# The peer_v half of a PEER layer: half of its columns as a dense product over all experts, the other half gathered and summed on VectorE

**Trace summary.** One profiled execution on the slowest core, in us unless ns is written; L12 is line 12 of the kernel. 1 busy time (PEld: TensorE's weight loads), 2 busy tenths in 40 slices (PEclk: granted clock), 3 DMA queues, 4 the chain that ended last, 5 costly groups with the idle time before them and its releaser, 6 DMA issues.

```text
span 2260.1 us, 20335 instructions
## 1 busy us (share of the span) xinstructions
PE 1899.0 (84%) x6492; PEld 1177.5 (52%) x6492; DVE 1195.1 (53%) x1669; ACT 593.7 (26%) x1197; POOL 844.9 (37%) x1043
## 2 busy tenths in 40 slices
PE   6999999999999978973997777777777777777779
PEld 5888778888888867861432222222232222222234
DVE  5565444545656454896567644444444444444440
ACT  5444445555544452011101101010010101001011
POOL 0000000000000000566678785665566565666541
PEclk9999899999999999996999999999999999999999
DMA  7555345555565542979999999999999999999996
GB/s 234 187 186 187 130 149 199 183 186 188 192 232 182 190 138 95 372 298 361 420 420 420 420 421 420 421 420 420 420 421 420 420 420 421 421 420 420 420 421 267
DMA packets 167201, 709.81 MB, mean 314 GB/s; under 512 B 21218, under 2 KB 21730, under 8 KB 100706
## 3 DMA queue, kind: packets, MB, share of 16 engines
q0 software_dynamic: 74944, 542.67, 58.3%
q1 hardware_dynamic: 89986, 166.25, 21.6%
q10 hardware_dynamic: 2208, 0.07, 0.1%
HBM read 706.85 MB, written 2.10 MB: 314 GB/s over the span
## 4 chain that ended last, share of the span: by engine, by line
PE 45%; DMA 40%; DVE 10%; POOL 3%; issue 2%; ACT 1%; POOLq 0%; DVEq 0%; ACTq 0%
DMA expert_rows<-in_peer_u,idx_u 33%; PE ps L1179 33%; PE ps L1420 6%; DMA expert_rows<-in_peer_v,idx_v 5%; DVE expert_rows L1126 5%; PE ps L1393 3%; POOL expert_rows L368 2%; DMA gains<-in_ln_mix_g 1%; PE ps L1212 1%; POOL idx_v L380 1%; PE ps L1201 1%; POOL idx_u L393 0%; PE ps L1228 0%; PE ps L1251 0%; PE ps L1250 0%
## 5 line engine op out<-in xcount | busy, mean ns | idle before, releaser
L1420 PE MATMUL ps<-expert_rows,stage 128*128 128x512 f32 x2048 | 931.8, 602 | 315.3 <-DMA expert_rows<-in_peer_v,idx_v 270.0
L1126 DVE CUSTOM_DVE_ANT_0 expert_rows<-expert_rows,normed 128x2048 f32<-128x2048 f32 x256 | 583.5, 2292 | 570.7 <-DMA expert_rows<-in_peer_u,idx_u 569.2
L1420 PEld LDWEIGHTS ps<-expert_rows,stage 128*128 128x128 f32 x2048 | 373.9, 190 | 873.0 <-issue 822.7
L1179 PE MATMUL ps<-weight_parts,rowsT_parts 128*128 128x512 f32 x3264 | 756.7, 392 | 1.4 <-DVE rowsT_parts L1039 1.4
L1179 PEld LDWEIGHTS ps<-weight_parts,rowsT_parts 128*128 128x128 f32 x3264 | 612.6, 189 | 129.6 <-issue 1.8
L787 DVE TENSOR_TENSOR weight_parts<-weight_ring,weight_parts 128x1024 fp32r<-128x1024 f32 x272 | 331.2, 1225 | 337.6 <-ACT weight_parts L433 336.8
L433 ACT ACTIVATE weight_parts<-weight_ring 128x1024 fp32r<-128x1024 f32 x272 | 286.9, 1060 | 373.9 <-PE ps L1179 371.2
L368 POOL DMA_INDIRECT expert_rows<-in_peer_u,idx_u x256 | 294.7, 1151 | 39.8 <-issue 29.0
L380 POOL COPY idx_v<-expert_idx 128x1 uint32 (+1 forms) x256 | 179.2, 700 | 327.3 <-PE ps L1420 327.0
L368 POOL DMA_INDIRECT expert_rows<-in_peer_v,idx_v x256 | 268.0, 1047 | 48.4 <-DVE acts L1126 24.3
L716 ACT ACTIVATE tri<-acts 128x8 f32 (+1 forms) x32 | 6.7, 208 | 985.9 <-DVE acts L1126 985.9
(11 more groups left out here) (197 smaller groups left out, 746.3 us busy)
## 6 DMA issues: line engine op xcount, KB each, us to landing
weight_ring<-in_w_in SPq DMA_DIRECT2D x88, 1024.0 KB, 4.9
weight_ring<-in_w_out SPq DMA_DIRECT2D x16, 1024.0 KB, 5.0
weight_ring<-in_w_peer_q SPq DMA_DIRECT2D x13, 1024.0 KB, 5.6
weight_ring<-in_w_mkv SPq DMA_DIRECT2D x8, 1024.0 KB, 4.9
weight_ring<-in_w_fox_up SPq DMA_DIRECT2D x8, 1024.0 KB, 5.0
weight_ring<-in_w_ret_up SPq DMA_DIRECT2D x8, 1024.0 KB, 5.0
weight_ring<-in_w_mq SPq DMA_DIRECT2D x4, 1024.0 KB, 5.1
weight_ring<-in_w_mo SPq DMA_DIRECT2D x4, 1024.0 KB, 5.0
```

Source lines behind the costliest of these rows:

```text
L1126: V.tensor_tensor_reduce(out=urows[k], in0=urows[k], in1=hh[:, tile, :], scale=1.0, scalar=0.0, op0=ALU.mult, op1=ALU.add, accum_out=acts[ ...
L1179: ins = T.matmul(ps[:, 2 * par + t, :], hTs[:, rp, k0 + KU * i + kk, t * P:(t + 1) * P], ws[:, wp, n % NRING, kk, :], start=i == 0 and kk ...
L1420: ins = T.matmul(ps[:, 4 * tile + b, :], diag[k], vrows[k][:, b * CW:(b + 1) * CW], start=False, stop=last and k == NG - 1)
```

**Starting point.**

| | before |
|---|---|
| time, median of 3 (lowest to highest) | 2263.52 us (2262.72 to 2263.53) |
| span of the profiled execution | 2260.1 us |
| PE (TensorE) busy | 1899.0 us, 84% |
| DVE (VectorE) busy | 1195.1 us, 53% |
| ACT (ScalarE) busy | 593.7 us, 26% |
| POOL (GpSimd) busy | 844.9 us, 37% |
| DMA bytes, mean rate | 709.81 MB, 314 GB/s |
| of these by the queue of the gathers (q0) | 542.67 MB |

**Task.**

```python
h = _rms(x, ln_g)
q = (h @ w_q).reshape(b, s_len, PEER_HEADS, 2, PEER_QUERY_DIM // 2)
sc = jnp.einsum('bshpd,hpkd->bshpk', q, sub_keys)           # 8 heads, 2 x 128 keys
s_top, i_top = lax.top_k(sc, 16)
cand = s_top[..., 0, :, None] + s_top[..., 1, None, :]
cidx = i_top[..., 0, :, None] * 128 + i_top[..., 1, None, :]
s_fin, pos = lax.top_k(cand.reshape(...), 16)
e_idx = jnp.take_along_axis(cidx.reshape(...), pos, axis=-1)  # 128 experts per token
gate = jax.nn.softmax(s_fin, axis=-1)
# for each block of 128 tokens; ii, gg are its (128, 128) indices and gates
act = jnp.einsum('tkd,td->tk', peer_u[ii], hh)
w = gg * jax.nn.gelu(act)
out = jnp.einsum('tk,tkd->td', w, peer_v[ii])
# x + out is returned
```

**Modification.**

- The columns of peer_v are split. Columns 0 to 1023 are still gathered per slot, 4 KB a row, into a ring of six buffers, and VectorE adds each, times its weight, to the residual. For columns 1024 to 2047 all 16,384 rows are read in order, 128 rows (4 KB each) a transfer, into a ring of four buffers where the normed tokens were, and TensorE multiplies them with a weight matrix of (experts x tokens) in 128 steps of four matmuls.
- That matrix, `wide`, is 128 x 128 x 128 for each tile. It is made per token: VectorE compares the two key numbers of the token's 128 experts with 0 to 127 (`make_hot`), ScalarE scales one of the two by the weights (`scale_hot`), TensorE multiplies the two (`spread_weights`), and ScalarE (in tile 1 ScalarE and VectorE in turn) stores the product (`store_wide`). Four tokens are a group, 32 groups a tile.
- Tile 0 is spread between the dot products of tile 1. The dense transfers and products, and the gathers of peer_v, begin when all dot products are done; `wide` of tile 1 lies in the buffers of the peer_u ring. VectorE spreads tile 1 before it adds gathered rows.
- The gathers of peer_u run alone before that. The diagonal matrices, and the work of ScalarE on each group, are gone; gelu and the gate are applied per tile.

```diff
@@ -31,7 +31,12 @@
 NG = 8
 GROUPS = SLOTS // NG
 AHEAD = 4
-LAG = 2
+HALF = D // 2
+NVG = 6
+NVD = 4
+GT = 4
+NWG = P // GT
+NHOT = 2
 
 
 FQ, FK, FV, FF = 0, 1024, 2048, 3072
@@ -113,14 +116,17 @@
         mv = sb("mean_var", [P, 4, 2])
 
         idx = sb("expert_idx", [P, TT * SLOTS + NG], u32)
+        half_idx = rope[:, :, :, :].rearrange("p a t d -> p (a t d)").bitcast(u32)
         gate = sb("expert_gate", [P, TT * PH, TOPK])
+        lx, le = (gate[:, TT * i:TT * i + TT, 0:8] for i in range(2))
         ibu = sb("idx_u", [P, 2 * NG], u32)
-        ibv = sb("idx_v", [P, 2 * NG], u32)
-        acts = sb("acts", [P, 2, NG])
-        gel = tri
-        wgt = sb("weights", [P, NG])
-
-        diag = [stage[:, s // 4, (s % 4) * P:(s % 4 + 1) * P] for s in range(NG)]
+        acts = tri
+        keys = vs[:, :, :, :].rearrange("p a b c -> p (a b c)")
+        key_bits = keys[:, 256:512].bitcast(u32)
+        keysT_of = [qs[:, t, :].rearrange("p (e n) -> p e n", n=P) for t in range(TT)]
+        wT_of = [mask[:, t * P:(t + 1) * P] for t in range(TT)]
+        hot = [x.rearrange("p (e t n) -> p e t n", e=2, n=P)
+               for x in (flat_att[:, 0:1024], stage[:, :, :].rearrange("p t n -> p (t n)"))]
 
         tv = flat_att[:, 0:64].rearrange("p (q k) -> p q k", k=TOPK)
         tif = flat_att[:, 64:128].rearrange("p (t h k) -> p t h k", h=2, k=TOPK)
@@ -149,9 +155,15 @@
             big = esb("big", [P, 14336])
 
 
-        rows = sb("expert_rows", [P, 16, D])
-        urows = [rows[:, 4 + k, :] for k in range(NG)]
-        vrows = [rows[:, k if k < 4 else k + 8, :] for k in range(NG)]
+        late = sb("late", [P, 38912])
+        urows = [late[:, 8192 + D * k:8192 + D * (k + 1)] for k in range(NG)]
+        vgath = [late[:, 32768 + HALF * k:32768 + HALF * (k + 1)] for k in range(NVG)]
+        vdense = [hh[:, :, :].rearrange("p t d -> p (t d)")[:, HALF * k:HALF * (k + 1)] for k in range(NVD)]
+
+
+        wide0 = late[:, 0:32768].rearrange("p (c i t) -> p c i t", c=4, t=P)[:, 0:4:3]
+        wide1 = late[:, 8192:24576].rearrange("p (c i t) -> p c i t", c=2, t=P)
+        wide = [wide0, wide1]
         ws_hi, hT_hi = ws[:, 0].bitcast(f32), hTs[:, 0].bitcast(f32)
         qk = big[:, 0:8192].rearrange("p (c n) -> p c n", n=CH * SEQ)
         qkh = big[:, 0:8192].rearrange("p (h t) -> p h t", t=SEQ)
@@ -341,11 +359,18 @@
                 sp.wait_ge(*pq_used(p - 7 if p < 10 else p - 4))
                 dst, done, _ = pq_place(p)
                 sp.dma_start(dst, cols(w_pq, p % NRING * KPC * P, KPC, p // NRING * CW, CW)).then_inc(done, 16)
+            for i in range(NKEY):
+                if i < NVD:
+                    sp.wait_ge(dotted, TT * SLOTS)
+                else:
+                    sp.wait_ge(vd_used, i - NVD + 1)
+                sp.dma_start(vdense[i % NVD], peer_v[0, i * NKEY:(i + 1) * NKEY, HALF:D]).then_inc(vd_ready[i % NVD], 16)
+            sp.wait_ge(vgathered, TT * SLOTS)
             for t in range(TT):
-                for half in range(2):
-                    sp.wait_ge(out_ready, 4 * t + 2 * half + 2)
-                    a, b = half * D // 2, (half + 1) * D // 2
-                    sp.dma_start(out[0, t * P:(t + 1) * P, a:b], xa[:, t, a:b]).then_inc(stored, 16)
+                sp.dma_start(out[0, t * P:(t + 1) * P, 0:HALF], xa[:, t, 0:HALF]).then_inc(stored, 16)
+            for t in range(TT):
+                sp.wait_ge(dense_out, 2 * t + 2)
+                sp.dma_start(out[0, t * P:(t + 1) * P, HALF:D], xa[:, t, HALF:D]).then_inc(stored, 16)
             sp.wait_ge(stored, 2 * 16 * TT)
 
 
@@ -365,20 +390,12 @@
             pool.dma_start(ffn_gain, ln_ffn_g[0:1, :].to_broadcast([P, D])).then_inc(ffg_in, 16)
 
             def gather(dst, table, index, done):
-                pool.indirect_dma_start(out=dst, out_offset=None, in_=table[0],
+                pool.indirect_dma_start(out=dst, out_offset=None, in_=table,
                                         in_offset=bass.IndirectOffsetOnAxis(ap=index, axis=0)).then_inc(done, 16)
 
 
             def column(n):
                 return idx[:, n:n + 1] if isinstance(n, int) else idx[:, ds(n, 1)]
-
-            def v_step(m, j, first):
-
-                if not first:
-                    pool.wait_ge(accumulated, m - (NG - 1))
-                pool.wait_ge(idxv_staged, m + 1)
-                pool.tensor_copy(ibv[:, (j + 1) % 16:(j + 1) % 16 + 1], column(m + 1)).then_inc(idxv_staged, 1)
-                gather(vrows[j % NG], peer_v, ibv[:, j:j + 1], v_ready[j % NG])
 
             def u_step(n, j, i=None):
 
@@ -391,30 +408,24 @@
                     pool.wait_ge(routed, n // 16 + 2)
                 pool.wait_ge(idxu_staged, n + 1)
                 pool.tensor_copy(ibu[:, (j + 1) % 16:(j + 1) % 16 + 1], column(n + 1)).then_inc(idxu_staged, 1)
-                gather(urows[j % NG], peer_u, ibu[:, j:j + 1], u_ready[j % NG])
+                gather(urows[j % NG], peer_u[0], ibu[:, j:j + 1], u_ready[j % NG])
 
             pool.wait_ge(routed, 1)
             pool.memset(idx[:, TT * SLOTS:], 0)
-            pool.tensor_copy(ibv[:, 0:1], idx[:, 0:1]).then_inc(idxv_staged, 1)
             pool.tensor_copy(ibu[:, 0:1], idx[:, 0:1]).then_inc(idxu_staged, 1)
             for n in range(AHEAD * NG):
                 u_step(n, n % 16)
-
-            pool.wait_ge(scores_done, PH)
-
-            n_u = (AHEAD - LAG) * NG
-            for m in range(4):
-                v_step(m, m, True)
-            for j in range(n_u):
-                u_step(AHEAD * NG + j, j)
-                for m in range(2 * j + 4, min(2 * j + 6, 2 * n_u)):
-                    v_step(m, m % 16, m < NG)
-            with pool.Fori((2 * AHEAD - LAG) * NG // 16, TT * SLOTS // 16) as i:
+            with pool.Fori(AHEAD * NG // 16, TT * SLOTS // 16) as i:
                 for j in range(16):
                     u_step(16 * i + j, j, i)
-                    v_step(16 * i + (j - LAG * NG), j, False)
-            for j in range(LAG * NG):
-                v_step(TT * SLOTS - LAG * NG + j, j % 16, False)
+
+            v_halves = peer_v[0].rearrange("e (h d) -> (e h) d", h=2)
+            pool.wait_ge(half_ready, TT)
+            for n in range(TT * SLOTS):
+                if n >= NVG:
+                    pool.wait_ge(vgathered, n - NVG + 1)
+                c = n % TT * SLOTS + n // TT
+                gather(vgath[n % NVG], v_halves, half_idx[:, c:c + 1], vg_ready[n % NVG])
 
 
         @block.scalar
@@ -709,66 +720,50 @@
                     act.wait_ge(scores_done, h + 1)
                     nc.scalar.activation(scores1[:, h, :], ps[:, M + 2 + h % 2, 0:2 * NKEY], ACT.Copy).then_inc(scores1_stored, 1)
 
-            def act_gelu(g, par):
-
-                act.wait_ge(dotted, NG * g + NG)
-                dst = gel[:, g * NG:(g + 1) * NG] if isinstance(g, int) else gel[:, ds(g * NG, NG)]
-                nc.scalar.activation(dst, acts[:, par, :], ACT.Gelu_apprx_tanh).then_inc(gelued, 1)
-
-            gates = gate[:, :, :].rearrange("p h k -> p (h k)")
-
-            def act_weights(g):
-
-                act.wait_ge(gelued, g + 1)
-                if not (isinstance(g, int) and g == 0):
-                    act.wait_ge(diag_ready, NG * g)
-                for k in range(NG):
-                    n = g * NG + k
-                    a, b = (gel[:, n:n + 1], gates[:, n:n + 1]) if isinstance(n, int) else (gel[:, ds(n, 1)], gates[:, ds(n, 1)])
-                    nc.scalar.activation(wgt[:, k:k + 1], a, ACT.Copy, scale=b).then_inc(weighted, 1)
-                for k in range(NG):
-                    act.wait_ge(weighted, g * NG + k + 1)
-                    if not (isinstance(g, int) and g == 0):
-                        act.wait_ge(accumulated, (g - 1) * NG + k + 1)
-                    nc.scalar.activation(diag[k], ident[:, :], ACT.Copy, scale=wgt[:, k:k + 1]).then_inc(diag_ready, 1)
-
             def gate_exp(t):
                 act.wait_ge(sfin_ready, t + 1)
                 nc.scalar.activation(gate[:, t * PH:(t + 1) * PH, :], gate[:, t * PH:(t + 1) * PH, :],
                                      ACT.Exp).then_inc(gexp, 1)
 
-            store_queries(0)
-            store_queries(1)
-            act_gelu(0, 0)
-            store_queries(2)
-            act_gelu(1, 1)
-            store_queries(3)
-            act_gelu(2, 0)
+            def gelu_acts(t):
+                act.wait_ge(dotted, (t + 1) * SLOTS)
+                nc.scalar.activation(acts[:, t * SLOTS:(t + 1) * SLOTS], acts[:, t * SLOTS:(t + 1) * SLOTS],
+                                     ACT.Gelu_apprx_tanh).then_inc(gelued, 1)
+
+            def store_wT(t):
+                act.wait_ge(wT_done, t + 1)
+                nc.scalar.activation(wT_of[t], ps[:, 1, 0:P], ACT.Copy).then_inc(wT_stored, 1)
+                act.wait_ge(wT_stored, t + 1)
+
+            def scale_hot(t, g):
+
+                q = t * NWG + g
+                act.wait_ge(hot_ready, q + 1)
+                for k in range(GT):
```

(234 more changed lines are left out.)

**Effect.** The kernel now needs 4.8% more time.

The changed kernel takes 2368.32 us (median of 4 runs, 2363.04 to 2373.52) against 2263.12 us for the kernel before on the same chip. The ratio is 1.0476, 95% interval 1.0457 to 1.0494: slower by 105 us. The forecast was 2250 us, with 2288 us as the upper end of its range.

A forecast was written before the change was run, and what follows sets the result against it. Transfers were taken to bound the kernel. peer_u to 1669 us, spreading to 1742 us, 490 us of DMA to 2232 us, last additions and store to 2242 us, then overhead and jitter gave 2250 us, range 2222 to 2288 us.

The forecast's parts named there:

- the transfers bound the kernel before: From about 1050 us to 2200 us of the kernel before, transfers set the time: DMA share 1.01 at 420 GB/s.
- the change saves 67 MB: Gathers of 537 MB become 470 MB of gathered and dense reads; 67 MB less is 160 us at 420 GB/s.
- the routing, which was to end at 1185 us: After 32 dot products near 1049 us, four groups of eight (17.7 us) with four routings (16 us each) lead to 1185 us.
- each of the last 184 peer_u rows takes 2.50 us: After routing, eight rows wait in the ring; the other 184 at 2.50 us end at 1645 us.
- 24 us for comparisons and small steps: In tile 1's peer_u stretch, 19 us for comparisons and 5 us for small steps, reaching 1669 us.
- The 19 us for the one-hot comparisons: In tile 1, three comparisons of 1.2 us beside eight dot products exceed their 20 us of DMA: +19 us.
- the sum: The forecast's adding up of stretches, from dot products ending near 1049 us to 2250 us.
- spreading tile 1 takes 73 us with the DMA nearly idle: After peer_u, 32 groups of spreading take 73 us, to 1742 us; DMA nearly idle once ten slots are full.
- The 2.3 us a group: In tile 1's spreading, each of 32 groups takes 2.3 us; ScalarE has 4 x 0.39 us and half a store.
- the rest is transfers at 400 GB/s, 490 us: The last 196 MB of peer_v take the DMA 490 us at 400 GB/s; TensorE needs 472 us; the stretch ends at 2232 us.
- The slower way: After peer_u, 4 KB rows at 390 GB/s and 100 us spreading take 603 us, not 563: 2286 us; chance of slower 0.26.
- the terms for the end of the program and for jitter: Last additions and store take 2232 us to 2242 us; 3 us beyond the span and 5 us of jitter give 2250 us.

**Why the prediction was wrong.**

**The main cause.** In the changed kernel peer_u is gathered alone, so VectorE takes dot products almost back to back. The dot product reads two tensors from SBUF (the on-chip memory), and a GpSimd instruction that comes to read SBUF while it runs waits until it ends. GpSimd does two such instructions per gather, a copy of the index column and the gather itself; their means rose from 0.37 and 1.15 us to 1.19 and 1.61 us, GpSimd was busy for 539 of 570 us, and the last 192 peer_u rows came at 3.03 us each (1191 to 1772 us) instead of the 2.50 us that the transfers need. With the copy alone taken out the kernel took 2250.65 us instead of 2368.32 us. With the dot product replaced by a sum of the same length that reads one tensor, it took 2245.03 us, with the copy at 0.28 and the gather at 0.96 us. The kernel before took 2260.95 us beside these two, so either edit takes the whole slowdown away.

The Trainium skill says it as a rule ("SBUF — State Buffer", section "Who interferes with whom"): a VectorE instruction with two SBUF inputs contends with a GpSimd instruction that reads SBUF, because its second input comes through the interface that they share, and a tensor_reduce never does. The traces agree: a copy took 2.35 us beside the dot product and 0.18 us beside the reduction; with the reduction in place it still took 0.87 to 0.95 us beside a 1.22 us comparison of two tensors.

Point by point:

- **That the transfers bound the kernel before, and that the change saves 67 MB:** right. The bytes fell from 709.81 to 643.00 MB. With the copy and the spreading of tile 1 both left out, the kernel took 2164.01 us, 97 us below the kernel before on that chip. As an estimate, 67 MB are worth 160 us at 420 GB/s, and in the routing stretch (1050 to 1200 us) 270 GB/s flow instead of 420, which takes 54 us back; that leaves 106 us, close to the 97 us.
- **That after the routing, which was to end at 1185 us, each of the last 184 peer_u rows takes 2.50 us, so that with 24 us for comparisons and small steps peer_u ends at 1669 us:** this is the step that failed. It had terms for the transfers and for VectorE and none for GpSimd. The last 192 rows began at 1191 us and took 581 us instead of 484 us, and the last dot product ended at 1772 us, 103 us late. With the copy out they began at 1185 us and the last dot product ended at 1661 us, so the terms that were there were sound. The 19 us for the one-hot comparisons were real in kind: beside them the rows came at 2.64 us each, about 12 us over 2.50 us for the 85 rows concerned, while the rows ahead of them came at 2.2 to 2.4 us.
- **That GpSimd could be left out of the sum**, which the forecast did without saying why: its two means before add to 1.52 us, well below 2.50 us. But they were means beside a VectorE that took a dot product every 5 us. In the trace before, a peer_v index copy took 1.77 us and ended with a dot product, where a peer_u index copy clear of one took 0.20 us: the cost was there to be read, and it depends on how close together the dot products are, which is what the change altered.
- **That spreading tile 1 takes 73 us with the DMA nearly idle:** right in kind, undersized. The dense product began 87 us after the last dot product ended, +14 us. Leaving this stretch out took 85 us off the time (2283.72 us). The 2.3 us a group were priced as ScalarE's work alone, but ScalarE was busy for only 53 of the 87 us. The engines wait for one another: ScalarE for VectorE's comparisons 29 us, VectorE for TensorE's products 28 us. TensorE's granted clock was 0.50, the lower of its two levels (1.2 GHz), through the peer_u stretch, in which it had little to do, and 0.62 on average in the spreading, so mostly at the lower level still; its eight records of a group's four products took up to 2.1 us there. What the higher clock would have given back was not measured. The first gathers of peer_v did not wait for the last dot product: six were issued from 1763.7 us on, and those bytes are part of the 42 GB/s of this stretch.
- **That the rest is transfers at 400 GB/s, 490 us:** right. They ran at 409 GB/s while both streams were open; the dense product ended near 2300 us, and the gathers that were left ran on alone, at 341 GB/s, until the last sum ended at 2354 us. From the start of the dense product to the last sum it was 495 us. TensorE was busy in all of that stretch until 2300 us (3.45 us for a step of four products, priced at 3.69 us), but the gathers ended it.
- **The slower way:** it was looked for in 4 KB rows at 390 GB/s and a spreading of 100 us, and priced at 2286 us (by its own terms, 40 us on top of 2250 us, it is 2290 us). The rows came at 409 GB/s and the spreading took 87 us. The slowdown came from an engine that no part of the forecast priced.

The sum of the misses is 103 + 14 + 5 us (the last stretch), less 3 us at the very end (7 us from the last sum to the end of the program instead of 10): 119 us, which is the distance from the forecast span of 2242 us to the measured 2361.2 us. That the kernel with the copy alone taken out took 2250.65 us, the forecast time to within 1 us, is in part luck: peer_u ended 8 us early, the spreading took 85 instead of 73 us and the last stretch 496 instead of 490 us, and the terms for the end of the program and for jitter, put too high, made up for the rest.

**What to carry to other kernels.**

Before making one stream of gathers run alone, price GpSimd at the new spacing of VectorE's instructions, not by its means of before: beside two-input operations laid end to end, each GpSimd instruction that reads SBUF waits up to the length of one VectorE instruction, so count them per gather and see whether they fit. Here one fits in the 2.48 us period and two do not, and that was worth 118 us. A stretch in which one phase waits for another to finish cost its full length here, where transfers bound what follows: 85 us with the DMA nearly idle, half of the 160 us that the saved bytes are worth.

**What the runs showed of the hardware that was not expected.**

- An indirect gather on GpSimd (one that fetches rows by a column of indices) is held up if a dot product has been running for more than about 0.04 us when it starts. It took 0.96 us when it began 0.12 us ahead of one or up to 0.044 us behind its start, and 3.07 us when it began 0.05 us behind it. Where it was held, it ended 0.81 to 0.84 us after the dot product, and that last part was not slowed by the next dot product, which had begun.
- A gather of 4 KB rows beside a dense stream of 4 KB rows together moved 409 GB/s, 97% of the 420 GB/s of the 8 KB rows.
- The dot product itself was hardly slowed by GpSimd: 2.28 to 2.30 us on average in the kernel after and in the experiments that kept it.
